# The feed-forward norm of a one-layer encoder: raw sums turned beside the output product, the root applied later

## The chip, the cores and the metric

The kernel runs on one core of a Trainium2 chip. The metric is the device time of one execution in microseconds (us). The engines are TensorE (PE, with its weight loads as PEld), VectorE (DVE), ScalarE (ACT), GpSimd (POOL) and SyncE (SP), which issues most DMAs. They run in parallel, each one its own instructions in order, and wait for each other by semaphores.

## The reference, cut to what matters

The input is one sequence of 512 tokens with 1024 features, in float32. One layer mixes tokens in three branches, merges these with gates, applies an output projection and adds the result to `x`. Then comes the part that the change touches:

```python
x = x + merged @ w_out[l]
h = rmsnorm(x, norm_ffn[l])            # y = x * rsqrt(mean(x*x) + EPS), times the norm's weight
gu = h @ ffn_w_gate_up[l]              # 1024 -> 2 * 2816
x = x + (jax.nn.silu(gu[..., :D_FF]) * gu[..., D_FF:]) @ ffn_w_down[l]
...
return rmsnorm(x, final_norm)
```

The factor rsqrt(...) is one number for each token, so it can be taken out of a product over features: (x * r) @ w equals r * (x @ w).

## The kernel before, in words

Every large product is made of three: an operand is split into a high part (`hi`, float32r) and the rest (`lo`), and `product` (L899) issues hi x hi, hi x lo and lo x hi into the same PSUM bank, at lines L901, L902 and L903. A PSUM bank holds 128 x 512 floats; there are eight.

**Weights.** They come in blocks of up to 1 MB. SP loads a block into one of three raw tiles (L672); ACT copies it as `w_hi` (in `A`, L1518), DVE subtracts to get `w_lo` (in `tt`, L1975). Both have two tiles each, so the split of a block can begin only when PE is done with the block before the last. On ACT and on DVE `prep(name)` is this step, and it stands at written-out places between the other work of the engine: the split of block n+1 stands at the head of the loop body of block n. PE waits for `w_lo` of a block with `need(name)` before it begins it.

**Output product.** `wo` has four blocks: two halves of 512 output features, and for each two parts `kk` of the contraction. A block has four token tiles t with 12 products each, 48 in all. Half 0 is in the banks 0 to 3, half 1 in 4 to 7, one bank for each token tile. When a bank is full, DVE adds it to `x1` (`residual`, L2540), tokens on partitions.

**Feed-forward norm.** For each token tile t, in turn: DVE adds the residual of half 1; ACT squares the 1024 features and sums them (`squares`); DVE forms the mean (L1994), ACT takes the square root, DVE forms the reciprocal with one Newton step (L2006, L2009, and `tt`), which gives `rstd[:, t]`; DVE scales the tile into `xs1` (L2560). PE turns (transposes) `xs1` in 128 x 128 pieces (`turn_x1`, L1472, 32 pieces) into eight banks, one for each group of 128 features. ACT and DVE split each bank into `hT_hi` and `hT_lo`, multiplying with the norm's weight (`split_T`, L1518 and L2019).

**Gate and up.** There are 22 weight blocks `gu`, f = 0 to 21, 48 products each: 24 give the gate bank `("g", f)`, 24 the up bank `("u", f)`, features on partitions and tokens along the bank. ACT applies silu to the gate bank (`gate_act`); DVE multiplies it into the up bank; ACT copies that as `act_hi`, DVE subtracts for `act_lo`.

**Down and end.** The down product sums over the 22 blocks into eight banks, tokens on partitions again; DVE adds each to `x1` (`add_glu`, L2573), and the final norm follows. POOL takes part in the end with a multiplication and is otherwise idle around the change, but for the load of `x` into `x1` (L881).

**What orders the work.** Nothing is scheduled by a planner: each engine's order is the order in which its block of the program is written. `psum_uses` (L122) gives each use of a bank its place; `claim` makes PE wait until the use before is released, `filled` and `released` make an engine wait for a bank.

Of the kernel before, what the change touches and what calls it, by code (L numbers as in the profile page):

```python
# [16 lines left out]
F32 = mybir.dt.float32  # L17
# [3 lines left out]
ALU = mybir.AluOpType  # L21
# [3 lines left out]
P = 128  # L25
# [96 lines left out]
def psum_uses():  # L122
# [149 lines left out]
    for k in range(KD):  # L272
        turn(("h2T", k), every)
    for f in range(NF):
        turn(("g", f), every)
        turn(("u", f), every)
    for half in range(2):
# [5 lines left out]
def hybrid_encoder_kernel(nc, tables, x, mem, positions, norm_mix, w_in, mla_q_norm, mla_w_uq, mla_kv_norm,  # L283
# [14 lines left out]
    with ctx:  # L298
# [27 lines left out]
        freq = put("freq", [P, ROPE // 2])  # L326
        rowsel = put("rowsel", [P, 10])
        block_fb = put("block_fb", [P, 2, 272])
        vcol = put("vcol", [P, NV])
# [103 lines left out]
        x1 = v("x1", [P, NT, D], 90)  # L433
        xs1 = v("xs1", [P, NT, D], 56)
        square3 = v("square3", [P, D], 72)
# [88 lines left out]
        merge_hi = sem("merge_hi")  # L524
        merge_lo = sem("merge_lo")
        glu_ready = sem("glu_ready")
        glu_hi = sem("glu_hi")
# [76 lines left out]

        ROOTS_BEFORE = {"x": 0, "mem": 2, "c": 3, "qk": 4, "o": 5, "ffn": 6, "final": NT + 6}

# [287 lines left out]
        def _(pe):  # L894
# [543 lines left out]
            for c in range(4):  # L1438
# [5 lines left out]
                for b in range(3):  # L1444
                    need(("br", c, b))
                    for j in range(2):
                        by_feature(("br", c, b, j), ("br", c, b), j * P, oT_hi[:, b], oT_lo[:, b], k_n=4)

            for half in range(2):
                for kk in range(2):  # L1450
                    if half == 0:

                        pe.wait_ge(merge_lo, 4 * (kk + 1))
                    need(("wo", half, kk))
                    wh, wl = hi(("wo", half, kk)), lo(("wo", half, kk))
                    for t in range(NT):
                        key = ("wo", half, t)
                        if kk == 0:
                            claim(pe, key)
                        for k in range(4):  # L1460
                            kg = 4 * kk + k
                            m = product(bank(key), mT_hi[:, kg, t * P:(t + 1) * P], mT_lo[:, kg, t * P:(t + 1) * P],
                                        wh[:, k, :], wl[:, k, :], kg == 0, kg == KD - 1)
                        if kk == 1:
                            m.then_inc(full(key), 1)
                    if kk == 0:
                        m.then_inc(w_part_used, 1)

            def turn_x1(k, t):
                if t == 0:  # L1470
                    claim(pe, ("h2T", k))
                m = pe.transpose(bank(("h2T", k))[:, t * P:(t + 1) * P], xs1[:, t, k * P:(k + 1) * P], ident[:, :])  # L1472
                if t == NT - 1:
                    m.then_inc(full(("h2T", k)), 1)


            for t in range(NT):
                pe.wait_ge(xs_ready, 2 * NT + NM + t + 1)
                for k in range(KD // 2):
                    turn_x1(k, t)  # L1480
            for k in range(KD // 2, KD):
                for t in range(NT):
                    turn_x1(k, t)
            for f in range(NF):
                need(("gu", f))
                by_feature(("g", f), ("gu", f), 0, hT_hi, hT_lo, source="h2T" if f == 0 else None)
                by_feature(("u", f), ("gu", f), P, hT_hi, hT_lo)
# [21 lines left out]
        def _(act):  # L1509
# [393 lines left out]
            for c in range(4):  # L1903
# [13 lines left out]
                for j in range(2):  # L1917
                    act.wait_ge(merge_sum, 2 * c + j + 1)
                    A(mT_hi[:, 2 * c + j, :], part[:, j, :]).then_inc(merge_hi, 1)
            for half in range(2):  # L1920
                for kk in range(2):
                    prep(after(("wo", half, kk)))
            root_tables()
            for t in range(NT):
                released(act, ("wo", 1, t))
                squares(x1[:, t, :], square3[:, :], small[:, 0, t:t + 1])
                root("ffn", small[:, 2, t:t + 1], small[:, 1, t:t + 1], t)
            for k in range(KD):
                split_T(("h2T", k), hT_hi[:, k, :], V_FFN + k)
            for f in range(NF):  # L1930
                prep(after(("gu", f)))
                filled(act, ("g", f))
                if f >= 2:
                    act.wait_ge(glu_ready, f - 1)
                ins = A(gate_act[:, f % 2, :], bank(("g", f)), ACT.Silu)
                ins.then_inc(free(("g", f)), 1)
                act.wait_ge(glu_ready, f + 1)
                A(act_hi[:, f, :], bank(("u", f))).then_inc(glu_hi, 1)
# [5 lines left out]
            def final_scale(t):  # L1944
                A(y_out[:, t, :], y_out[:, t, :], scale=rstd[:, t:t + 1]).then_inc(y_ready[t], 1)

# [19 lines left out]
        def _(dve):  # L1966
# [581 lines left out]
            for half in range(2):  # L2548
                for kk in range(2):
                    prep(after(("wo", half, kk)))  # L2550
                if half == 0:
                    dve.wait_ge(x1_landed, 16)
                for t in range(NT if half == 0 else 1):
                    residual(half, t)
            for t in range(NT):
                if t + 1 < NT:
                    residual(1, t + 1)
                dve.wait_ge(ssq_ready, NT + NM + t + 1)
                rsqrt("ffn", slice(t, t + 1), D, rstd[:, t:t + 1], t)
                dve.tensor_scalar(xs1[:, t, :], x1[:, t, :], rstd[:, t:t + 1], None, ALU.mult).then_inc(xs_ready, 1)  # L2560
            for k in range(KD):
                split_T(2 * KD + 4 + k, ("h2T", k), hT_hi[:, k, :], hT_lo[:, k, :], V_FFN + k)
            for f in range(NF):
                prep(after(("gu", f)))
                key = ("u", f)
                filled(dve, key)
# [6 lines left out]
            def add_glu(half, t):  # L2573

                key = ("down", half, t)
                filled(dve, key)
                xv = x1[:, t, 512 * half:512 * half + 512]
                tt(xv, xv, bank(key), ALU.add).then_inc(x2_ready, 1)

# [5 lines left out]
            def final_means(b):  # L2585
                dve.wait_ge(ssq_ready, 3 * NT + NM + 2 * b + 2)
                dve.scalar_tensor_tensor(out=small[:, 1, 2 * b:2 * b + 2], in0=small[:, 0, 2 * b:2 * b + 2], scalar=EPS,
# [5 lines left out]
            add_glu(1, 3)  # L2593
            root_of("final", slice(0, 2), rstd[:, 0:2], 0, rstd_final)
            final_means(1)
            root_of("final", slice(2, 4), rstd[:, 2:4], 1, rstd_final)
            dve.wait_ge(rstd_final, 2)
            dve.wait_ge(xw_ready, 2 * NT)
            for t in (2, 3):
                dve.tensor_scalar(y_out[:, t, :], y_out[:, t, :], rstd[:, t:t + 1], None, ALU.mult).then_inc(y_ready[t], 1)  # L2600

# [23 lines left out]
```

## Time and profile before

| what | value |
|---|---|
| time, median of 3 runs | 1078.17 us (1076.6 to 1078.98) |
| profiled execution: span, the only time that its page gives | 1077.6 us |
| PE busy | 1042.8 us (97%) |
| DVE busy | 522.1 us (48%) |
| ACT busy | 380.0 us (35%) |
| POOL busy | 135.0 us (13%) |
| mean granted TensorE clock | 0.991 |

The span runs from the first to the last instruction of the profiled execution. The granted clock is a share of 2.4 GHz: 1.00 is 2.4 and 0.50 is 1.2 GHz. In a timeline each row gives the start in us from the span's start, the length in us, the engine, the line, the operation, what it writes and reads, the count of instructions in the row (x16), and in brackets how long the engine was idle before it and what ended that. The length of a PE instruction contains its way through the array, so consecutive ones overlap: the distance of the starts is what one costs.

### The profile page before, as it was taken

Reading aid. Unit: us, or ns where it says so; the run is one execution under the profiler, and the core shown is the slowest. Engines: PE = TensorE matmul, PEld = TensorE weight load, DVE = VectorE, ACT = ScalarE, POOL = GpSimd, SP = SyncE. Lnnn points to the kernel's source line nnn. Section 1 sums busy time; section 2 is a strip of 40 time slices with the busy share of each in tenths; the row PEclk is TensorE's granted clock in tenths of the full one; section 3 lists DMA queues with packets and bytes.
Section 4 is the critical chain, followed back from the end, with each engine's and each line's share of the span. In section 5 each row is a group of like instructions: output and inputs, shape, how many; then the busy total and the mean of one; then the engine's idle time right before and its main releaser. Section 6 shows DMA issues by size and latency. Waiting matters only on the chain.

```text
span 1077.6 us, 14413 instructions
## 1 busy us (share of the span) xinstructions
PE 1042.8 (97%) x5926; PEld 867.7 (81%) x5926; DVE 522.1 (48%) x731; ACT 380.0 (35%) x570; POOL 135.0 (13%) x207
## 2 busy tenths in 40 slices
PE   8999999999989998999999999999999999999995
PEld 7889798856678897888888888778888888888884
DVE  6775446567666788464251525453333333322313
ACT  6535545654432212442232312343222222311312
POOL 4000000525763231000000000000000000000201
PEclk9999999999999999999999999999999999999998
DMA  8322320000100013114232336323333333233201
GB/s 294 127 80 87 117 69 2 1 1 11 21 12 1 2 40 118 59 40 137 78 106 70 118 98 215 98 63 94 95 101 89 107 82 113 79 117 109 90 17 78
DMA packets 104001, 87.18 MB, mean 81 GB/s; under 512 B 13110, under 2 KB 93698, under 8 KB 103937
## 3 DMA queue, kind: packets, MB, share of 16 engines
q1 hardware_dynamic: 102288, 81.80, 25.1%
q0 software_dynamic: 1488, 4.40, 1.1%
q8 instruction: 47, 0.77, 0.3%
q14 instruction: 18, 0.14, 0.0%
q10 hardware_dynamic: 160, 0.07, 0.0%
HBM read 83.64 MB, written 2.62 MB: 80 GB/s over the span
## 4 chain that ended last, share of the span: by engine, by line
PE 93%; DVE 4%; ACT 1%; issue 1%; DMA 0%; POOL 0%; DVEq 0%; ACTq 0%; POOLq 0%
PE psum L901 24%; PE psum L902 24%; PE psum L903 24%; PE psum L1206 2%; PE psum L1213 2%; PE psum L1226 1%; PE psum L1305 1%; PE psum L1361 1%; PE psum L1180 1%; PE psum L1349 1%; PE psum L1278 1%; PE psum L1335 1%; PE psum L1166 1%; PE psum L1100 1%; PE psum L1029 1%
## 5 line engine op out<-in xcount | busy, mean ns | idle before, releaser
L1975 DVE TENSOR_TENSOR w_lo<-w_raw,w_hi 128x2048 fp32r<-128x2048 f32 (+2 forms) x81 | 167.5, 2068 | 232.5 <-ACT w_hi L1518 232.5
L901 PE MATMUL psum<-hT_hi,w_hi 128*128 128x512 f32 (+1 forms) x712 | 278.1, 391 | 2.1 <-DVE hT_lo L2019 1.0
L903 PE MATMUL psum<-hT_hi,w_lo 128*128 128x512 f32 (+1 forms) x712 | 277.2, 389 | 0.0
L902 PE MATMUL psum<-hT_lo,w_hi 128*128 128x512 f32 (+1 forms) x712 | 277.0, 389 | 0.0
L1518 ACT ACTIVATE w_hi<-w_raw 128x2048 fp32r<-128x2048 f32 (+2 forms) x82 | 141.4, 1725 | 157.2 <-PE psum L903 145.0
L901 PEld LDWEIGHTS psum<-hT_hi,w_hi 128*128 128x128 f32 (+1 forms) x712 | 133.2, 187 | 31.3 <-issue 2.3
L903 PEld LDWEIGHTS psum<-hT_hi,w_lo 128*128 128x128 f32 (+1 forms) x712 | 133.2, 187 | 28.2
L902 PEld LDWEIGHTS psum<-hT_lo,w_hi 128*128 128x128 f32 (+1 forms) x712 | 133.3, 187 | 27.8
L1975 DVE TENSOR_TENSOR psum<-gate_act,psum 128x512 f32<-128x512 f32 x22 | 15.3, 696 | 119.4 <-PE psum L903 119.4
L901 PE MATMUL psum<-w_hi,act_hi 128*128 128x512 f32 x176 | 68.5, 389 | 0.0
L902 PE MATMUL psum<-w_lo,act_hi 128*128 128x512 f32 x176 | 68.5, 389 | 0.0
L903 PE MATMUL psum<-w_hi,act_lo 128*128 128x512 f32 x176 | 68.5, 389 | 0.0
L1518 ACT ACTIVATE act_hi<-psum 128x512 fp32r<-128x512 f32 x22 | 13.2, 600 | 122.6 <-DVE psum L1975 122.6
L2065 DVE SCALAR_TENSOR_TENSOR dnT<-psum,vcol,dnT 128x510 f32<-128x510 f32 (+1 forms) x48 | 36.0, 749 | 13.5 <-ACT dnT L1518 12.1
L1518 ACT ACTIVATE p_tok<-psum,smax 128x512 f32<-128x512 f32 (+1 forms) x48 | 29.6, 616 | 33.2 <-DVE smax L2299 24.6
L1518 ACT ACTIVATE sig<-psum 128x512 f32<-128x512 f32 x24 | 14.0, 599 | 76.4 <-PE psum L903 76.4
L901 PEld LDWEIGHTS psum<-w_hi,act_hi 128*128 128x128 f32 x176 | 33.0, 188 | 6.9
L903 PEld LDWEIGHTS psum<-w_hi,act_lo 128*128 128x128 f32 x176 | 33.0, 188 | 6.9
L902 PEld LDWEIGHTS psum<-w_lo,act_hi 128*128 128x128 f32 x176 | 33.0, 188 | 6.7
L901 PE MATMUL psum<-oT_hi,w_hi 128*128 128x512 f32 x96 | 37.3, 389 | 0.0
L902 PE MATMUL psum<-oT_lo,w_hi 128*128 128x512 f32 x96 | 37.3, 389 | 0.0
L903 PE MATMUL psum<-oT_hi,w_lo 128*128 128x512 f32 x96 | 37.3, 389 | 0.0
(311 smaller groups left out, 1577.5 us busy)
## 6 DMA issues: line engine op xcount, KB each, us to landing
w_raw<-in_w_in_dram SPq DMA_DIRECT2D x23, 1024.0 KB
w_raw<-in_ffn_w_gate_up_dram SPq DMA_DIRECT2D x44, 512.0 KB
w_raw<-in_ffn_w_down_dram SPq DMA_DIRECT2D x10, 1024.0 KB
w_raw<-in_mem_w_kv_dram SPq DMA_DIRECT2D x4, 1024.0 KB
w_raw<-in_w_out_dram SPq DMA_DIRECT2D x4, 1024.0 KB
x_tok<-in_x_dram SPq DMA_DIRECT2D x4, 512.0 KB, 5.6
w_raw<-in_w_branch_mla_dram SPq DMA_DIRECT2D x4, 512.0 KB
w_raw<-in_w_branch_dn_dram SPq DMA_DIRECT2D x4, 512.0 KB
```

The source lines that it names most:

```text
L901: pe.matmul(o, s_hi, m_hi, start=first, stop=False)
L902: pe.matmul(o, s_hi, m_lo, start=False, stop=False)
L903: return pe.matmul(o, s_lo, m_hi, start=False, stop=last)
L1029: pe.matmul(bank(key, P, cols), q_of(h)[:, t * P:(t + 1) * P], k_of(h), start=True, stop=True).then_inc(full(key), 1)
L1100: m = pe.transpose(bank(key, QK)[:, j * P:(j + 1) * P], qk_tok[:, t % 2, h * QK:(h + 1) * QK], ident[:, :])
L1166: pe.matmul(bank(key), lhs_rows[q, d, :], rhs_rows[q, d, p, :, :].rearrange("p j n -> p (j n)"), start=True, stop=True).then_inc(full(key), 1)
L1180: m = pe.matmul(bank(key)[:, j * P:(j + 1) * P], dnT[half, 4 + j, t * P:(t + 1) * P], rhs, start=True, stop=True)
L1206: pe.matmul(bank(key), qT[:, h, t * P:(t + 1) * P], kT[:, h, :], start=True, stop=True).then_inc(full(key), 1)
L1213: m = pe.transpose(bank(key)[:, k * P:(k + 1) * P], p_tok[:, n % 2, k * P:(k + 1) * P], ident[:, :])
L1518: return nc.scalar.activation(o, i, f, **kw)
L1975: return dve.tensor_tensor(o, a, b, op)
L2065: ins = dve.scalar_tensor_tensor(out=dnT[:, ct, a:b], in0=bank(key)[:, a + s:b + s], scalar=vcol[:, c:c + 1], in1=dnT[:, ct, a:b], op0=ALU ...
```

## The change

The residual sums are turned as they are, without the root:

- After the first block of half 1, PE turns the features of half 0 (`low_k`, 16 pieces). In the second block of half 1, after the 12 products of token tile t, it turns the features of half 1 (`high_k`) of tile t-1, four pieces. All eight turned groups use the banks 0 to 3.
- Gate/up block 0 is issued in parts: gate over `low_k`, then the last four turns, up over `low_k`, gate over `high_k`, up over `high_k`.
- The squares are taken in halves of 512 features. One root is taken for all four token tiles.
- After block 0, PE multiplies an all-over copy of `rstd` with the identity (`spread_rstd`, four small products), which gives a bank `rbc` with each token's root on all partitions. ACT copies it to SBUF.
- DVE multiplies each gate bank by `rbc` before ACT's silu. The up bank stays unscaled; the last residual add multiplies by `rstd[:, t]`.
- The low turned groups are split on ACT and DVE between the `prep` of the last `wo` block and that of `gu` 0, the high ones after the root.
- ACT copies `rbc`, and DVE waits for that copy, ahead of their loops over f.
- The final norm uses other columns of `rstd`.

```diff
@@ -270,10 +270,11 @@
         for t in range(NT):
             use(("wo", half, t), 4 * half + t)
     for k in range(KD):
-        turn(("h2T", k), every)
+        use(("h2T", k), k % 4)
+    use(("rbc",), 7)
     for f in range(NF):
-        turn(("g", f), every)
-        turn(("u", f), every)
+        use(("g", f), (2 * f + 4) % 8)
+        use(("u", f), (2 * f + 5) % 8)
     for half in range(2):
         for t in range(NT):
             use(("down", half, t), 4 * half + t)
@@ -325,6 +326,7 @@
         ones = put("ones", [P, P])
         freq = put("freq", [P, ROPE // 2])
         rowsel = put("rowsel", [P, 10])
+        rbc = at("rbc", [P, SEQ], F32, top[0])
         block_fb = put("block_fb", [P, 2, 272])
         vcol = put("vcol", [P, NV])
         pos_i = put("pos_i", [P, NT], I32)
@@ -431,7 +433,6 @@
         mT_lo = v("mT_lo", [P, KD, SEQ], 16, F32R)
 
         x1 = v("x1", [P, NT, D], 90)
-        xs1 = v("xs1", [P, NT, D], 56)
         square3 = v("square3", [P, D], 72)
         act_hi = v("act_hi", [P, NF, SEQ], 0, F32R)
         act_lo = v("act_lo", [P, NF, SEQ], 2 * NF, F32R)
@@ -523,6 +524,8 @@
         osplit_lo = sem("osplit_lo")
         merge_hi = sem("merge_hi")
         merge_lo = sem("merge_lo")
+        rstd_ffn = sem("rstd_ffn")
+        g_scaled = sem("g_scaled")
         glu_ready = sem("glu_ready")
         glu_hi = sem("glu_hi")
         x2_ready = sem("x2_ready")
@@ -602,7 +605,7 @@
                     (mla_q_norm[0], V_Q, 2), (mla_kv_norm[0], V_KV, 2)]
 
 
-        ROOTS_BEFORE = {"x": 0, "mem": 2, "c": 3, "qk": 4, "o": 5, "ffn": 6, "final": NT + 6}
+        ROOTS_BEFORE = {"x": 0, "mem": 2, "c": 3, "qk": 4, "o": 5, "ffn": 6, "final": 7}
 
         block = ctx.enter_context(nc.Block())
 
@@ -1446,6 +1449,16 @@
                     for j in range(2):
                         by_feature(("br", c, b, j), ("br", c, b), j * P, oT_hi[:, b], oT_lo[:, b], k_n=4)
 
+            def turn_x1(t, ks):
+                released(pe, ("wo", ks[0] // 4, t))
+                for k in ks:
+                    if t == 0:
+                        claim(pe, ("h2T", k))
+                    m = pe.transpose(bank(("h2T", k))[:, t * P:(t + 1) * P], x1[:, t, k * P:(k + 1) * P], ident[:, :])
+                    if t == NT - 1:
+                        m.then_inc(full(("h2T", k)), 1)
+
+            low_k, high_k = range(KD // 2), range(KD // 2, KD)
             for half in range(2):
                 for kk in range(2):
                     if half == 0:
@@ -1463,27 +1476,44 @@
                                         wh[:, k, :], wl[:, k, :], kg == 0, kg == KD - 1)
                         if kk == 1:
                             m.then_inc(full(key), 1)
+                        if (half, kk) == (1, 1) and t > 0:
+                            turn_x1(t - 1, high_k)
                     if kk == 0:
                         m.then_inc(w_part_used, 1)
-
-            def turn_x1(k, t):
-                if t == 0:
-                    claim(pe, ("h2T", k))
-                m = pe.transpose(bank(("h2T", k))[:, t * P:(t + 1) * P], xs1[:, t, k * P:(k + 1) * P], ident[:, :])
-                if t == NT - 1:
-                    m.then_inc(full(("h2T", k)), 1)
-
-
-            for t in range(NT):
-                pe.wait_ge(xs_ready, 2 * NT + NM + t + 1)
-                for k in range(KD // 2):
-                    turn_x1(k, t)
-            for k in range(KD // 2, KD):
+                    if (half, kk) == (1, 0):
+                        for t in range(NT):
+                            turn_x1(t, low_k)
+
+            def part_feature(key, f, c0, ks):
+                if ks[0] == 0:
+                    claim(pe, key)
+                wh, wl = hi(("gu", f)), lo(("gu", f))
+                for k in ks:
+                    released(pe, ("h2T", k))
+                    last = product(bank(key), wh[:, k, c0:c0 + P], wl[:, k, c0:c0 + P], hT_hi[:, k, :], hT_lo[:, k, :],
+                                   k == 0, k == KD - 1)
+                if ks[-1] == KD - 1:
+                    last.then_inc(full(key), 1)
+
+            def spread_rstd():
+                key = ("rbc",)
+                pe.wait_ge(rstd_ffn, 1)
+                claim(pe, key)
                 for t in range(NT):
-                    turn_x1(k, t)
-            for f in range(NF):
+                    m = pe.matmul(bank(key)[:, t * P:(t + 1) * P], rstd[:, t:t + 1].broadcast_to([P, P]), ident[:, :],
+                                  start=True, stop=True)
+                m.then_inc(full(key), 1)
+
+            need(("gu", 0))
+            part_feature(("g", 0), 0, 0, low_k)
+            turn_x1(NT - 1, high_k)
+            part_feature(("u", 0), 0, P, low_k)
+            part_feature(("g", 0), 0, 0, high_k)
+            part_feature(("u", 0), 0, P, high_k)
+            spread_rstd()
+            for f in range(1, NF):
                 need(("gu", f))
-                by_feature(("g", f), ("gu", f), 0, hT_hi, hT_lo, source="h2T" if f == 0 else None)
+                by_feature(("g", f), ("gu", f), 0, hT_hi, hT_lo)
                 by_feature(("u", f), ("gu", f), P, hT_hi, hT_lo)
             for half in range(2):
                 for f0 in range(0, NF, 4):
@@ -1917,19 +1947,29 @@
                 for j in range(2):
                     act.wait_ge(merge_sum, 2 * c + j + 1)
                     A(mT_hi[:, 2 * c + j, :], part[:, j, :]).then_inc(merge_hi, 1)
+            def ffn_squares(half, t):
+                released(act, ("wo", half, t))
+                squares(x1[:, t, 512 * half:512 * half + 512], square3[:, 512 * half:512 * half + 512],
+                        small[:, 0, NT * half + t:NT * half + t + 1], D ** -0.5)
+
             for half in range(2):
-                for kk in range(2):
-                    prep(after(("wo", half, kk)))
-            root_tables()
-            for t in range(NT):
-                released(act, ("wo", 1, t))
-                squares(x1[:, t, :], square3[:, :], small[:, 0, t:t + 1])
-                root("ffn", small[:, 2, t:t + 1], small[:, 1, t:t + 1], t)
-            for k in range(KD):
+                prep(after(("wo", half, 0)))
+                if half == 1:
+                    for k in range(KD // 2):
+                        split_T(("h2T", k), hT_hi[:, k, :], V_FFN + k)
+                prep(after(("wo", half, 1)))
+                if half == 1:
+                    root_tables()
+                for t in range(NT):
+                    ffn_squares(half, t)
+            root("ffn", small[:, 2, 0:NT], small[:, 1, 0:NT])
+            for k in range(KD // 2, KD):
                 split_T(("h2T", k), hT_hi[:, k, :], V_FFN + k)
+            filled(act, ("rbc",))
+            A(rbc[:, :], bank(("rbc",))).then_inc(free(("rbc",)), 1)
             for f in range(NF):
                 prep(after(("gu", f)))
-                filled(act, ("g", f))
+                act.wait_ge(g_scaled, f + 1)
                 if f >= 2:
                     act.wait_ge(glu_ready, f - 1)
                 ins = A(gate_act[:, f % 2, :], bank(("g", f)), ACT.Silu)
@@ -1942,7 +1982,7 @@
                         small[:, 0, NT * half + t:NT * half + t + 1], D ** -0.5)
 
             def final_scale(t):
-                A(y_out[:, t, :], y_out[:, t, :], scale=rstd[:, t:t + 1]).then_inc(y_ready[t], 1)
+                A(y_out[:, t, :], y_out[:, t, :], scale=rstd[:, 32 + t:33 + t]).then_inc(y_ready[t], 1)
 
             for half in range(2):
                 for f0 in range(0, NF, 4):
@@ -2546,22 +2586,26 @@
                 ins.then_inc(free(key), 1)
 
             for half in range(2):
-                for kk in range(2):
-                    prep(after(("wo", half, kk)))
+                prep(after(("wo", half, 0)))
+                if half == 1:
+                    for k in range(KD // 2):
+                        split_T(2 * KD + 4 + k, ("h2T", k), hT_hi[:, k, :], hT_lo[:, k, :], V_FFN + k)
+                prep(after(("wo", half, 1)))
                 if half == 0:
                     dve.wait_ge(x1_landed, 16)
-                for t in range(NT if half == 0 else 1):
+                for t in range(NT):
                     residual(half, t)
-            for t in range(NT):
-                if t + 1 < NT:
-                    residual(1, t + 1)
-                dve.wait_ge(ssq_ready, NT + NM + t + 1)
-                rsqrt("ffn", slice(t, t + 1), D, rstd[:, t:t + 1], t)
-                dve.tensor_scalar(xs1[:, t, :], x1[:, t, :], rstd[:, t:t + 1], None, ALU.mult).then_inc(xs_ready, 1)
-            for k in range(KD):
+            dve.wait_ge(ssq_ready, 3 * NT + NM)
+            dve.scalar_tensor_tensor(out=small[:, 1, 0:NT], in0=small[:, 0, 0:NT], scalar=EPS, in1=small[:, 0, NT:2 * NT],
+                                     op0=ALU.add, op1=ALU.add).then_inc(ms_ready, 1)
+            root_of("ffn", slice(0, NT), rstd[:, 0:NT], 0, rstd_ffn)
+            for k in range(KD // 2, KD):
                 split_T(2 * KD + 4 + k, ("h2T", k), hT_hi[:, k, :], hT_lo[:, k, :], V_FFN + k)
+            released(dve, ("rbc",))
             for f in range(NF):
                 prep(after(("gu", f)))
+                filled(dve, ("g", f))
+                tt(bank(("g", f)), bank(("g", f)), rbc[:, :], ALU.mult).then_inc(g_scaled, 1)
                 key = ("u", f)
                 filled(dve, key)
                 released(dve, ("g", f))
@@ -2575,7 +2619,8 @@
                 key = ("down", half, t)
                 filled(dve, key)
                 xv = x1[:, t, 512 * half:512 * half + 512]
-                tt(xv, xv, bank(key), ALU.add).then_inc(x2_ready, 1)
+                dve.scalar_tensor_tensor(out=xv, in0=bank(key), scalar=rstd[:, t:t + 1], in1=xv, op0=ALU.mult,
+                                         op1=ALU.add).then_inc(x2_ready, 1)
 
             for half in range(2):
                 for f0 in range(0, NF, 4):
@@ -2583,7 +2628,7 @@
                 for t in range(NT if half == 0 else 1):
                     add_glu(half, t)
             def final_means(b):
-                dve.wait_ge(ssq_ready, 3 * NT + NM + 2 * b + 2)
+                dve.wait_ge(ssq_ready, 4 * NT + NM + 2 * b + 2)
                 dve.scalar_tensor_tensor(out=small[:, 1, 2 * b:2 * b + 2], in0=small[:, 0, 2 * b:2 * b + 2], scalar=EPS,
                                          in1=small[:, 0, NT + 2 * b:NT + 2 * b + 2], op0=ALU.add, op1=ALU.add).then_inc(ms_ready, 1)
 
@@ -2591,13 +2636,13 @@
             add_glu(1, 2)
             final_means(0)
             add_glu(1, 3)
-            root_of("final", slice(0, 2), rstd[:, 0:2], 0, rstd_final)
+            root_of("final", slice(0, 2), rstd[:, 32:34], 0, rstd_final)
             final_means(1)
-            root_of("final", slice(2, 4), rstd[:, 2:4], 1, rstd_final)
+            root_of("final", slice(2, 4), rstd[:, 34:36], 1, rstd_final)
             dve.wait_ge(rstd_final, 2)
             dve.wait_ge(xw_ready, 2 * NT)
             for t in (2, 3):
-                dve.tensor_scalar(y_out[:, t, :], y_out[:, t, :], rstd[:, t:t + 1], None, ALU.mult).then_inc(y_ready[t], 1)
+                dve.tensor_scalar(y_out[:, t, :], y_out[:, t, :], rstd[:, 32 + t:33 + t], None, ALU.mult).then_inc(y_ready[t], 1)
 
 
 # ---- launch: one core; inputs and outputs as the reference has them ----
```

## Rows read from the trace of the kernel before

**Rows 1.** The page: busy time by engine, and the chain that ended last.

```profile
PE 1042.8 (97%) x5926; PEld 867.7 (81%) x5926; DVE 522.1 (48%) x731; ACT 380.0 (35%) x570; POOL 135.0 (13%) x207
...
PE 93%; DVE 4%; ACT 1%; issue 1%; DMA 0%; POOL 0%; DVEq 0%; ACTq 0%; POOLq 0%
```

**Rows 2.** Windows (stretch, length, busy of five engines, PEclk, DMA, GB/s) around the norm.

```profile
698.49:707.32 8.83, 5.47 (x34) 4.99 (x32) 6.66 (x20) 4.72 (x10) 0.00 (x0) 0.81 0.00 0
687.61:698.49 10.88, 10.88 (x49) 8.96 (x48) 7.25 (x18) 7.04 (x11) 0.00 (x0) 1.00 0.36 97
707.32:718.29 10.97, 10.97 (x51) 9.09 (x49) 5.11 (x6) 5.15 (x6) 0.00 (x0) 1.00 0.36 97
```

**Rows 3.** Timeline of PE between the output product and gate/up block 0.

```profile
698.49 1.03 PE L1472 MATMUL psum<-ident,xs 128*128 128x128 f32 x8
701.49 0.66 PE L1472 MATMUL psum<-ident,xs 128*128 128x128 f32 x4 [1.96 <-DVE xs L2560]
703.54 4.02 PE L1472 MATMUL psum<-ident,xs 128*128 128x128 f32 x20 [1.39 <-DVE xs L2560]
707.32 0.48 PE L901 MATMUL psum<-hT_hi,w_hi 128*128 128x512 f32 x1
```

**Rows 4.** Timeline of PE at another place: 16 turns between products.

```profile
468.21 1.91 PE L1434 MATMUL psum<-ident,o_tok 128*128 128x128 f32 x16
469.88 0.47 PE L901 MATMUL psum<-hT_hi,w_hi 128*128 128x512 f32 x1
470.19 0.39 PE L902 MATMUL psum<-hT_lo,w_hi 128*128 128x512 f32 x1
```

**Rows 5.** Timeline of PE: products that spread a reciprocal with the identity.

```profile
251.46 1.04 PE L1236 MATMUL psum<-ident,rinv 128*64 128x128 f32 x16
```

**Rows 6.** Timeline of ACT, from the turned banks to gate/up block 1.

```profile
704.05 4.74 ACT L1518 ACTIVATE hT_hi<-psum,vcol 128x512 fp32r<-128x512 f32 x8 [2.32 <-PE psum L1472]
708.63 1.96 ACT L1518 ACTIVATE w_hi<-w_raw 128x2048 fp32r<-128x2048 f32 x1
...
719.22 0.60 ACT L1518 ACTIVATE act_hi<-psum 128x512 fp32r<-128x512 f32 x1 [5.57 <-DVE psum L1975]
719.72 1.91 ACT L1518 ACTIVATE w_hi<-w_raw 128x2048 fp32r<-128x2048 f32 x1
```

**Rows 7.** Timeline of DVE, from the last output block to gate/up block 1.

```profile
689.81 2.29 DVE L1975 TENSOR_TENSOR w_lo<-w_raw,w_hi 128x2048 fp32r<-128x2048 f32 x1 [8.58 <-ACT w_hi L1518]
692.02 0.68 DVE L1975 TENSOR_TENSOR x<-x,psum 128x512 f32<-128x512 f32 x1
...
700.68 0.75 DVE L2560 TENSOR_SCALAR xs<-x,rstd 128x1024 f32<-128x1024 f32 x1
...
704.77 5.36 DVE L2019 SCALAR_TENSOR_TENSOR hT_lo<-psum,vcol,hT_hi 128x512 fp32r<-128x512 f32 x8 [1.29 <-ACT hT_hi L1518]
710.62 2.29 DVE L1975 TENSOR_TENSOR w_lo<-w_raw,w_hi 128x2048 fp32r<-128x2048 f32 x1 [0.49 <-ACT w_hi L1518]
...
721.66 2.29 DVE L1975 TENSOR_TENSOR w_lo<-w_raw,w_hi 128x2048 fp32r<-128x2048 f32 x1 [1.11 <-ACT w_hi L1518]
```

**Rows 8.** Windows around two spells of low clock, and an idle microsecond without one.

```profile
699.50:703.50 4.00, 0.68 (x5) 0.42 (x4) 3.15 (x13) 1.42 (x4) 0.00 (x0) 1.00 0.00 0
703.50:706.50 3.00, 2.96 (x14) 2.96 (x15) 1.73 (x3) 2.45 (x5) 0.00 (x0) 0.50 0.00 0
706.50:707.30 0.80, 0.80 (x8) 0.80 (x7) 0.80 (x2) 0.80 (x2) 0.00 (x0) 0.75 0.00 0
...
424.00:427.00 3.00, 3.00 (x14) 3.00 (x15) 2.93 (x6) 1.91 (x1) 0.00 (x0) 0.50 0.48 170
...
306.00:307.00 1.00, 0.00 (x0) 0.00 (x0) 0.96 (x2) 0.60 (x2) 0.83 (x3) 1.00 0.00 0
```

**Rows 9.** DVE groups by form: line, operation, count, busy us and mean ns.

```profile
L2019 DVE SCALAR_TENSOR_TENSOR hT_lo<-psum,vcol,hT_hi 128x512 fp32r<-128x512 f32 x16 | 10.7, 744 | 1.8 <-ACT hT_hi L1518 1.8
...
L1975 DVE TENSOR_TENSOR x<-x,psum 128x512 f32<-128x512 f32 x16 | 10.7, 685 | 17.0 <-PE psum L903 17.0
```

## The prediction

> **What bounds the kernel now.** I read the page's busy times and chain first, then the windows around the feed-forward norm, then the timelines of the three engines there. TensorE is busy 97% of the span and carries 93% of the chain that ended last [rows 1], so a change counts only where it alters what TensorE does or waits for. The windows show where it does not work: the last output block (48 products) takes 10.88 us, 0.227 each, gate/up block 0 takes 10.97, and between them lie 8.83 us without a product [rows 2]. The PE timeline shows what fills them: 32 turns, and idle times of 1.96 and 1.39 us in which a turn waits for DVE's scaled `xs1`, that is for residual, squares, root and scaling of one token tile at a time [rows 3]. The last 20 turns ran 4.02 us because the granted clock was 0.50 (1.2 GHz) for 3 us and 0.75 on average for 0.8 more, 3.4 us low in all, after a stretch in which PE was busy 0.68 of 4.0 us [rows 8].
>
> **What goes.** The 8.83 us, plus 0.08 for the longer first product at 707.32 [rows 3]: 8.91 us. Scaling, and three of the four root chains, vanish from DVE and ACT.
>
> **Turns among the products.** At full clock 16 turns between products cost 469.88 - 468.21 = 1.67, and the product behind them steps 0.31 (to 470.19) instead of 0.23: 1.75 us [rows 4]. Four turns: 4 x 0.104 + 0.08 = 0.5. So 16 low ones cost 1.75 and four groups of four 2.0.
>
> **A wait in the last output block.** Start the clock at 687.61, where that block began before [rows 2]. The turns end at 689.36, two tiles of it (24 products, 5.44) at 694.80. The next turn needs `x1` with the residual of (half 1, tile 0). On DVE that residual now stands behind four splits and the w_lo of gate/up 0, whose w_hi on ACT stands behind four splits of ACT. The splits start when the first bank is full, after 13 turns, about 689.16. ACT's eight took 704.05 to 708.63, 0.573 each [rows 6], so w_hi starts at 691.45; w_lo 1.94 later (719.72 to 721.66 [rows 6, 7]); the residual 2.21 after that and 0.68 long [rows 7], seen by PE 0.06 later (as 700.68 + 0.75 was at 701.49 [rows 7, 3]): 696.34. PE idles 1.54 us.
>
> **Through gate/up 0.** 696.34 + 0.5 + 2.72 + 0.5 + 2.72 + 0.5 = 703.28 ends the output block. Then g low 2.72, turns 0.5, and u low, g high, u high 8.16: 714.66. Nothing waits here. Tile 3's products end at 702.78 and its residual a microsecond later, against its turns at 706.0. The high splits follow those turns (about 706.8) at 0.573 (ACT) and 0.67 (DVE, 5.36 for 8 [rows 7]), the last ready near 710.3, against 711.3 when g high asks for it. The root chain ends before that, covered by eight microseconds of products; without them it would cost about 2, the step from one tile's turns to the next before (701.49 to 703.54 [rows 3]). The high turns use the banks of the low ones, needed at 696.3 and free at 689.16 + 0.72 + 2.68 = 692.6, by DVE's lag behind ACT (704.05 to 704.77 [rows 6, 7]) and four splits.
>
> **Spreading the root, and the wait behind it.** Four small products: the nearest row is 16 in 1.04 with half the columns [rows 5], 0.05 each; a turn of full width is 0.104. Bounds 0.2 and 0.8; I take 0.5, from the turn, which has the same shape. They issue from 714.66 on, and the last ends about 0.58 later, at 715.24 (three steps of 0.104 and its own 0.27). Now the queues matter. ACT's copy of `rbc` waits for them, and **ACT's w_hi of gate/up 1 stands behind that copy; DVE's w_lo of it stands behind a wait for the same copy.** Before, ACT made that w_hi at 708.63 and DVE ended w_lo at 710.62 + 2.29 = 712.91, 5.4 us before PE asked at 718.29 [rows 6, 7, 2]. Now: copy at 715.27, w_hi 0.50 later (719.22 to 719.72 [rows 6]), w_lo 1.94 later at 717.71, 2.29 long, 0.06 to PE: gate/up 1 starts at 720.06. PE idles 720.06 - 715.1 = 4.9 us. Behind the waiting PE stand all later products; behind waiting ACT and DVE only the weights and the gate product.
>
> **Sum without the clock.** 1.75 + 2.0 + 1.54 + 0.5 + 4.9 = 10.7 comes for 8.91 that goes: +1.8, the same as 720.06 against 718.29.
>
> **The clock.** Five idle microseconds exceed any idle stretch before which the rows show 1.00; one empty microsecond at 306 left it at 1.00 [rows 8]. After 699.5 to 703.5 it fell, and stayed 3.4 us low; 424 to 427 is a second such spell [rows 8]. The products after the wait run through it at half rate, so 3.4 us do the work of 1.7. Bounds: 0 (the spell falls inside the idle time) and 2.7 (it begins in it and lasts two thirds longer). I take +1.7, nearest to the spell at 703.5. The Trainium skill, "TensorE: Matmul & The Clock Gate", Part 1, advises otherwise: "For modeling, the ramp penalty is <1% of a typical kernel span; don't fit to a specific cold count." By it the term is left out and the sum stays +1.8; no row settles which holds at this place, the spells in rows 8 speak for keeping it.
>
> **What costs nothing.** Eight squares of 512 for four of 1024 lie on ACT beside products. The 22 scalings of the gate product by `rbc` cost DVE about 0.69 each (a tensor operation of that size from PSUM, 685 ns [rows 9]), 15 us; in each 10.9 us block DVE ends w_lo 5.7 us in (721.66 + 2.29 - 718.29 [rows 7, 2]), scaling at 6.4, and the result is not wanted before the block ends; without that cover 0.7 a block. PSUM banks move, but the last gate/up pair leaves the banks of the first down products, no new wait. SP's load into the slot of gate/up 1 moves from 712.9 to 720.0, seven of the three blocks (33 us) it has. The residual with scale is a SCALAR_TENSOR_TENSOR, 744 against 685 ns [rows 9]; only the last is on the path: +0.06. POOL's queue is not touched before the end.
>
> So +1.8 + 1.7 = +3.5 on the profiled execution, 1077.6 to 1081.1. Its span is the only time the page gives; the median of the runs is 1078.17, 0.6 above it, which I take as lying outside the change: 1078.17 + 3.5 = **1081.7**. A measurement here can tell about 0.2%, 2.2 us, from no change.
>
> **The rivals.** *The clock is no cost* (20%): the same two waits, but the spell is spent in idle time. For it: the granted clock survives some idle. Against: this idle is longer than any in rows 3 and 8. +1.8, 1080.0, no change. The Trainium skill's advice quoted above would come out here.
> *Two spells* (17%): the 1.54 us wait also drops the clock, or the one after 715 lasts longer. For it: 1.96 and 1.39 us of idle with four turns between them were enough. Against: 1.54 stands alone between products. +3.5 + 1.7 = +5.2, 1083.4.
> *The weights are not late* (7%), the other side: the place is PE's first product of gate/up 1; its price is 4.9 us. It decides if ACT begins that w_hi more than 4.9 us before PE ends gate/up 0, before about 710.8, as it did at 708.63. For it: the raw weights are there, ACT is free from about 709. Against: in the order of the changed queue the copy comes first and it needs PE's last products of that block. Then 5.8 comes for 8.91: -3.1, 1075.1.
>
> **How the numbers follow.** The forecast has 56%: +2.7 to +4.3, almost all above 0.2%; 3 of the 56 below. Slower: 53 + 17 = 70%; same: 20 + 3 = 23%; faster: 7%. The range runs from 1079.2 (no clock cost, 0.8 less in the waits) to 1084.2 (two spells and 0.8 more); outside it lie the faster case and the edges of both others, some 15 to 18%. The forecast's own range is 1080.9 to 1082.5.
>
> **What would show it.** Right: no idle time by `xs` but one of about 1.5 us before a turn, released by DVE's residual; one of about 4.9 us before the first product of gate/up 1, released by DVE's w_lo; a granted clock of 0.50 in the slices behind it; DVE's in-place tensor product at 22 more. Wrong: gate/up 1 starting without idle time (then the kernel is faster), a stall inside gate/up 0 (a split came late), or idle time in later gate/up blocks (the scaling delays the weights).

## The result, and the profile after

The changed kernel took 1081.83 us in the median of six runs (1081.55 to 1083.72), the kernel before in the same set 1078.13. The ratio is 1.0036, with an interval of 1.0024 to 1.0048: slower by 3.7 us. The forecast was 1081.7, slower.

The page of the changed kernel, busy times and chain, beside [rows 1]:

```profile
PE 1042.0 (96%) x5934; PEld 866.8 (80%) x5934; DVE 532.0 (49%) x731; ACT 381.4 (35%) x576; POOL 135.2 (13%) x207
...
PE 92%; DVE 3%; ACT 2%; issue 1%; DMA 1%; POOL 0%; SPq 0%; DVEq 0%; ACTq 0%; POOLq 0%
```

PE has as much work as before, and DVE ten microseconds more that do not show in the chain. What changed is what PE waits for. The waits of PE from 680 to 730 us (who waited for whom, us in total, times, longest):

```profile
PE psum L904 <- DVE w_lo L2015: 4.9, 1, 4.9
PE psum L1457 <- DVE x L2015: 1.5, 1, 1.5
```

No wait for `xs` is left [rows 3]. Two others stand in their place. The timeline of PE shows where (start, length, engine, line, operation, count, and in brackets the idle time before it):

```profile
685.76 1.91 PE L1457 MATMUL psum<-ident,x 128*128 128x128 f32 x16
687.42 0.48 PE L904 MATMUL psum<-w_hi,mT_hi 128*128 128x512 f32 x1
...
694.58 0.66 PE L1457 MATMUL psum<-ident,x 128*128 128x128 f32 x4 [1.46 <-DVE x L2015]
695.00 0.47 PE L904 MATMUL psum<-w_hi,mT_hi 128*128 128x512 f32 x1
...
712.90 1.05 PE L1503 MATMUL psum<-ident,rstd 128*128 128x128 f32 x8
718.83 0.61 PE L904 MATMUL psum<-hT_hi,w_hi 128*128 128x512 f32 x1 [4.88 <-DVE w_lo L2015]
719.24 0.63 PE L905 MATMUL psum<-hT_lo,w_hi 128*128 128x512 f32 x1
```

The 16 turns take 1.66 us and nothing is wrong with them. The first four high turns wait 1.46 us. After the spread PE waits 4.88 us, and the products behind that start 0.41 to 0.43 apart, where 0.23 is the usual step. The two queues that PE waits for, first ACT's timeline, then DVE's:

```profile
689.68 1.93 ACT L1548 ACTIVATE w_hi<-w_raw 128x2048 fp32r<-128x2048 f32 x1
...
713.99 0.60 ACT L1548 ACTIVATE rbc<-psum 128x512 f32<-128x512 f32 x1 [7.00 <-PE psum L1503]
714.49 1.90 ACT L1548 ACTIVATE w_hi<-w_raw 128x2048 fp32r<-128x2048 f32 x1
```

```profile
691.64 2.29 DVE L2015 TENSOR_TENSOR w_lo<-w_raw,w_hi 128x2048 fp32r<-128x2048 f32 x1 [0.81 <-ACT w_hi L1548]
693.85 1.28 DVE L2015 TENSOR_TENSOR x<-x,psum 128x512 f32<-128x512 f32 x2
...
716.49 2.29 DVE L2015 TENSOR_TENSOR w_lo<-w_raw,w_hi 128x2048 fp32r<-128x2048 f32 x1 [8.48 <-ACT w_hi L1548]
```

ACT stood idle for 7.00 us ahead of the copy, with the weights of gate/up 1 next in its queue; DVE stood 8.48 us. Before, ACT's `w_hi` of gate/up 1 started at 708.63 [rows 6], here at 714.49. The windows (length, busy time of PE, PEld, DVE, ACT, POOL, granted clock, DMA share, GB/s) price the pieces:

```profile
685.76:718.83 33.07, 26.73 (x137) 22.11 (x135) 13.65 (x21) 14.92 (x23) 0.00 (x0) 1.00 0.12 32
718.83:731.47 12.64, 12.64 (x49) 10.28 (x49) 4.94 (x5) 3.59 (x4) 0.00 (x0) 0.86 0.61 167
731.47:742.35 10.88, 10.88 (x50) 9.01 (x48) 4.36 (x4) 3.00 (x3) 0.00 (x0) 1.00 0.34 96
719.00:722.00 3.00, 3.00 (x8) 2.34 (x9) 1.60 (x3) 1.74 (x3) 0.00 (x0) 0.51 0.66 188
```

From the low turns to gate/up 1 it is 33.07 us, where before 30.68 lay between the same two places (687.61 to 718.29 [rows 2]): +2.4. Gate/up 1 takes 12.64 at a mean clock of 0.86, the next block 10.88 at 1.00 again.

For the comparisons below one measure is useful, because it leaves out what varies between executions elsewhere: the **stretch** from the first low turn (before: from the first product of the last output block) to the first product of gate/up 2, in the one profiled execution of each kernel. The end of it in the kernel before is read from this window of its gate/up 1:

```profile
718.29:729.17 10.88, 10.88 (x49) 9.01 (x48) 3.68 (x3) 3.00 (x3) 0.00 (x0) 1.00 0.35 96
```

The stretch is 729.17 - 687.61 = 41.56 us before and 731.47 - 685.76 = 45.71 us after, +4.15. The spans of these two executions differ by 2.4 only (1077.6 and 1080.0), since the changed one reached the norm 1.85 us earlier, in work that the change does not touch.

### The profile page after: what moved, and what is told of

Read it like the earlier page. It is cut to its first block, busy times and chain, and to the rows that moved or that the text cites. A ratio compares the mean times of both kernels' runs of the same rounds, so it can differ in the third digit from the quotient of the medians.

```text
span 1080.0 us, 14443 instructions
## 1 busy us (share of the span) xinstructions
PE 1042.0 (96%) x5934; PEld 866.8 (80%) x5934; DVE 532.0 (49%) x731; ACT 381.4 (35%) x576; POOL 135.2 (13%) x207
## 4 chain that ended last, share of the span: by engine, by line
PE 92%; DVE 3%; ACT 2%; issue 1%; DMA 1%; POOL 0%; SPq 0%; DVEq 0%; ACTq 0%; POOLq 0%
PE psum L904 24%; PE psum L905 24%; PE psum L906 24%; PE psum L1209 2%; PE psum L1216 1%; PE psum L1229 1%; PE psum L1308 1%; PE psum L1364 1%; PE psum L1183 1%; PE psum L1352 1%; PE psum L1281 1%; PE psum L1338 1%; PE psum L1169 1%; DVE w_lo L2015 1%; PE psum L1103 1%
```

## The experiments

Two theories of the 4.9 us: the **order of the queues** (the weights stand behind the copy of `rbc`, and that behind PE's last products of the block), with a low clock as its consequence; against it, that the added work (turns, spread, scaling) is dear in itself. All ratios are to the kernel before, on the same chip in the same set. Experiments 1 to 4 are one set, 5 to 8 another; the changed kernel was timed in the second, not in the first. A low **spell** is a stretch in which the granted clock is 0.50.

**1. Weights first.** On ACT and DVE the split of gate/up 1 goes ahead of `rbc`.

```diff
+            prep(after(("gu", 0)))
             filled(act, ("rbc",))
...
+            prep(after(("gu", 0)))
             released(dve, ("rbc",))
...
             for f in range(NF):
-                prep(after(("gu", f)))
+                if f > 0:
+                    prep(after(("gu", f)))
```

> The changed kernel with the weights of gate/up 1 split ahead of the copy of rbc on ACT and ahead of the wait for it on DVE. Theory (the order of these two queues holds the weights back, 4.88 us, and the clock spell behind it costs 1.5 to 1.7): no idle time before gate/up 1, no 0.50 slices there, 1081.8 - 6.5 = 1075.3, ratio to the kernel before 0.9974. Rival (the spread, the turns and the scaling are dear in themselves, and the wait only shows the first of several): the idle time moves to the next gate/up block or stays over 2 us, 1079 to 1082, ratio 1.001 to 1.003. Rival (no cost of the clock): 1076.9, ratio 0.9989.

Measured: 1075.02 us against 1077.12, ratio 0.9981 (0.9973 to 0.9990); stretch 723.42 - 684.47 = 38.95. The one wait of PE that is left from 670 to 730 us, and ACT's timeline:

```profile
PE psum L1457 <- DVE x L2017: 1.4, 1, 1.4
```

```profile
705.57 1.94 ACT L1548 ACTIVATE w_hi<-w_raw 128x2048 fp32r<-128x2048 f32 x1
712.70 0.60 ACT L1548 ACTIVATE rbc<-psum 128x512 f32<-128x512 f32 x1 [5.20 <-PE psum L1503]
```

The same operations in another order on two engines turn a loss into a gain; ACT still idles 5.20 us for `rbc`, but the weights that PE waited for are no longer behind it. The stretch is 6.76 us shorter than after the change (45.71 - 38.95), 6.5 was expected; without a cost of the clock it would have been 4.88. The timed interval alone does not separate these two, since it holds both 0.9974 and 0.9989. The wait did not move to the next block.

**2. Residual first.** DVE's residual of (half 1, tile 0) goes ahead of the w_lo of gate/up 0.

```diff
                     for k in range(KD // 2):
                         split_T(2 * KD + 4 + k, ("h2T", k), hT_hi[:, k, :], hT_lo[:, k, :], V_FFN + k)
+                    residual(half, 0)
                 prep(after(("wo", half, 1)))
...
-                for t in range(NT):
+                for t in range(half, NT):
                     residual(half, t)
```

> The changed kernel with DVE's residual of (half 1, tile 0) ahead of the w_lo of gate/up 0. Theory (the wait of 1.46 us in the last output block is this residual's place in DVE's queue): that wait is gone, the wait before gate/up 1 stays 4.9 us, 1081.8 - 1.5 = 1080.3, ratio 1.0021. Rival (the wait goes back to the splits on ACT, or the tile after it waits in its place): idle time of over 0.7 us stays at the turns, 1081 to 1082, ratio 1.003.

Measured: 1081.13 us, ratio 1.0035 (1.0022 to 1.0048); stretch 731.51 - 686.40 = 45.11. The wait is gone, as expected: the only one from 680 to 730 is this, and DVE's timeline shows why:

```profile
PE psum L904 <- DVE w_lo L2015: 4.9, 1, 4.9
```

```profile
691.39 0.67 DVE L2015 TENSOR_TENSOR x<-x,psum 128x512 f32<-128x512 f32 x1
692.28 2.29 DVE L2015 TENSOR_TENSOR w_lo<-w_raw,w_hi 128x2048 fp32r<-128x2048 f32 x1 [0.22 <-ACT w_hi L1548]
```

But the time did not follow: the ratio is that of the changed kernel (1.0036), the expected 1.0021 lies just below the interval, and of 1.46 us the stretch gave 0.6. The rival's time came out, but not by its mechanism, for no idle time is left at the turns. The windows of this execution:

```profile
718.00:723.00 5.00, 5.00 (x12) 3.94 (x13) 2.50 (x4) 2.99 (x3) 0.00 (x0) 0.50 0.74 209
...
717.82:731.51 13.69, 13.69 (x49) 11.04 (x49) 4.93 (x5) 3.59 (x4) 0.00 (x0) 0.79 0.56 154
```

The wait of 4.88 us is the same to a hundredth, but the low clock behind it lasted longer, and gate/up 1 took 13.69 instead of 12.64. That this is what hid the gain is tested in experiments 3 and 6.

**3. The long wait filled.** PE issues 18 products that nobody uses while it would wait.

```diff
             spread_rstd()
+            claim(pe, ("g", 2))
+            for i in range(18):
+                pe.matmul(bank(("g", 2)), hT_hi[:, 0, 0:P], hT_hi[:, 1, :], start=True, stop=True)
             for f in range(1, NF):
```

> The changed kernel with 18 products of 512 columns added on PE after the spread, into a bank that the third gate block overwrites later; they fill 4.1 of the 4.9 us in which PE waits, and nothing waits for them. Theory (the spell at 0.50 follows the idle time and costs 1.6 us of products): the granted clock stays 1.00 after 718, gate/up 1 begins at the same distance from the last output block (33.1 us) and ends 1.6 us earlier, 1080.2, ratio 1.0020. Rival (the clock is no cost, or falls whatever PE does): 1081.8, ratio 1.0035.

Measured: 1080.36 us, ratio 1.0033 (1.0021 to 1.0045); stretch 728.56 - 684.46 = 44.10. The windows of the filled wait and of gate/up 1:

```profile
712.40:717.50 5.10, 4.37 (x21) 3.29 (x19) 2.30 (x2) 3.68 (x3) 0.00 (x0) 1.00 0.00 0
717.54:728.56 11.02, 11.02 (x48) 9.12 (x49) 4.85 (x5) 3.60 (x4) 0.00 (x0) 1.00 0.63 177
```

From the low turns to gate/up 1 it is 717.54 - 684.46 = 33.08 us, the 33.07 of the changed kernel, so the wait is as long as it was; but the clock stays at 1.00 and gate/up 1 takes 11.02 instead of 12.64. The low clock cost 1.6 us of products in the traced execution, as expected. The timed ratio does not show it: the expected 1.0020 lies just below its interval, and the rival's 1.0035 inside. With five runs the interval is 2.6 us wide, more than the 1.6 that are looked for; experiment 6 has the better test in time.

**4. Both orders mended** (the edits of 1 and 2 together).

> Both reorderings, weights of gate/up 1 ahead of rbc and the residual ahead of the weights of gate/up 0. Theory: neither wait, no spell, 1081.8 - 6.5 - 1.5 = 1073.8, ratio 0.9960: the 8.9 us of the gap before the change, less 32 turns (3.6) and the spread (0.9). Rival (one of the two waits returns when the other goes): 1075 to 1077, ratio 0.997 to 0.999.

Measured: 1074.12 us against 1077.12, ratio 0.9973 (0.9963 to 0.9982). It beats both kernels. The window from the low turns to gate/up 2:

```profile
684.21:721.50 37.29, 37.29 (x185) 31.24 (x184) 18.59 (x25) 18.42 (x27) 0.00 (x0) 1.00 0.24 67
```

PE is busy in all of the 37.29 us, 4.27 fewer than before and 8.42 fewer than after the change. The timed gain, 3.0 us, is below the 4.3 of the stretch, and the 0.9960 of the theory lies outside its interval. Neither wait came back in the trace, so the rival's mechanism is not seen, though its ratio came out. The traced execution is the fastest of the twelve (1071.75 us, at a mean granted clock of 0.996; the slowest two took 1076.24 and 1076.33 at 0.991 and 0.992), so the trace shows its fastest case; where the others lost time is not shown.

**5. The changed kernel again**, the base of the second set.

> The changed kernel itself once more, as the base of this set. Theory and rival alike: 4.9 us of idle time before gate/up 1, a spell at 0.50 behind it of 3 to 7 us, ratio to the kernel before 1.0035 (1.002 to 1.005).

Measured: 1081.67 us against 1077.71, ratio 1.0036 (1.0020 to 1.0052); stretch 729.95 - 684.33 = 45.62. The result repeats, with gate/up 1 in this window:

```profile
717.40:729.95 12.55, 12.55 (x49) 10.25 (x49) 4.94 (x5) 3.59 (x4) 0.00 (x0) 0.87 0.61 168
```

**6. Residual first and the long wait filled** (the edits of 2 and 3).

> The residual ahead of the weights of gate/up 0, and 18 added products that fill the wait before gate/up 1. The residual alone took its 1.46 us of waiting out of the trace, and the time did not follow. Theory (the low spell after the long wait lasted longer in that run and took it back: 2.7 us of products lost against 1.6): with the wait filled there is no spell, so both gains show, stretch from the low turns to gate/up 2 at 45.7 - 1.5 - 1.6 = 42.6 us, ratio 1.0010. Rival (the 1.46 us are taken back elsewhere, by a later wait): 44.1 us as with the filled wait alone, ratio 1.0025 to 1.0033.

Measured: 1078.66 us, ratio 1.0006 (0.9997 to 1.0015); stretch 729.54 - 687.13 = 42.41, where 42.6 was expected and 44.1 by the rival. Its two parts, up to gate/up 1 and gate/up 1 itself:

```profile
687.13:718.53 31.40, 30.63 (x156) 25.43 (x154) 13.65 (x21) 14.81 (x23) 0.00 (x0) 1.00 0.12 35
718.53:729.54 11.01, 11.01 (x48) 9.12 (x49) 4.84 (x5) 3.60 (x4) 0.00 (x0) 1.00 0.63 178
```

With the clock held up the residual's 1.46 us show in the stretch (44.10 - 42.41 = 1.69). In the time the two edits together give 1081.67 - 1078.66 = 3.0 us against experiment 5 of the same set, what 1.5 and 1.6 add up to. So the low clock took the residual's gain in the traced execution of experiment 2. Of the other four runs of that experiment no spell was seen, as they were not traced.

**7. Spread earlier.** PE's spread goes ahead of the products over the high features; ACT and DVE keep the order of the change.

```diff
             part_feature(("u", 0), 0, P, low_k)
+            spread_rstd()
             part_feature(("g", 0), 0, 0, high_k)
             part_feature(("u", 0), 0, P, high_k)
-            spread_rstd()
```

> The changed kernel with PE's four products that spread the root ahead of the gate product over the high features, not behind the whole block; the order of ACT and DVE is the change's. Theory (the copy of rbc comes late only because PE's products for it come last, and the weights queue behind it): copy 5.4 us earlier, w_lo of gate/up 1 ready about 0.5 us before PE asks, no idle time, no spell, 1.0975 - 1.1 as the weights-first kernel: stretch 39 us, ratio 0.998. Rival (the root is late, or PE waits for it): idle time of over 1 us at the spread or at gate/up 1, ratio 1.000 to 1.003.

("1.0975 - 1.1" in it is a slip of writing; the stretch and the ratio are what was expected.) Measured: 1075.95 us, ratio 0.9978 (0.9970 to 0.9987); stretch 723.82 - 684.87 = 38.95, equal to that of experiment 1. ACT's timeline:

```profile
707.66 0.60 ACT L1548 ACTIVATE rbc<-psum 128x512 f32<-128x512 f32 x1 [1.56 <-PE psum L1503]
708.16 1.91 ACT L1548 ACTIVATE w_hi<-w_raw 128x2048 fp32r<-128x2048 f32 x1
```

The copy still stands ahead of the weights, but it is let go earlier (22.79 us after the first low turn, against 28.23 after the change: 5.4, as expected), and the wait of PE is gone. Two edits on different engines, with the same work as the change, remove the same loss: its cause is that order, and neither the spread nor the copy is dear where nothing waits behind it.

**8. No scaling of the gate banks.** DVE's 22 multiplications by `rbc` are left out, and ACT reads the gate bank when it is full.

```diff
-                filled(dve, ("g", f))
-                tt(bank(("g", f)), bank(("g", f)), rbc[:, :], ALU.mult).then_inc(g_scaled, 1)
...
-                act.wait_ge(g_scaled, f + 1)
+                filled(act, ("g", f))
```

> The changed kernel without DVE's 22 multiplications of the gate banks by rbc: the gate product stays without its root, ACT reads it as soon as it is full. Theory (they lie beside products and cost nothing): ratio 1.0035, as the changed kernel in this set within 0.001, each gate/up block from the third on 10.88 us in both. Rival (they delay the weights or the activation in each block): up to 22 x 0.7 = 15 us less, ratio down to 0.990.

Measured: 1081.67 us, ratio 1.0037 (1.0023 to 1.0052), within 0.0001 of experiment 5. Its gate/up 2 takes 742.80 - 731.92 = 10.88 us, like that of the changed kernel, and from 725 to 1060 us PE waits for nothing in either trace. The scaling costs nothing that can be seen here; the rival's 15 us are out by far. The wait before gate/up 1 is 4.88 us again, but the low spell was longer, with 0.50 from 717 to 723:

```profile
718.89:731.92 13.03, 13.03 (x49) 10.60 (x50) 3.53 (x3) 2.99 (x3) 0.00 (x0) 0.84 0.58 162
```

## Why the prediction was right, point by point

- **What goes** (8.91 us): right. The waits for `xs` are gone, and with both orders mended PE works without a pause through the whole stretch (experiment 4).
- **Turns among the products**: 16 in 1.66 us, as the row of the other 16 said [rows 4]; four in 0.35 + 0.08 against the 0.5 taken.
- **The wait in the last output block**: 1.54 forecast, 1.46 measured, and its cause, the residual's place on DVE, shown by experiment 2.
- **The wait behind the spread**: 4.9 forecast, 4.88 measured; the queue order as its cause shown by experiments 1 and 7. This was the term that decided the sign, and it could be read from the code and four rows [rows 2, 6, 7].
- **The spread itself**: too small. I took 0.5, and it came out as eight instructions for the four products, 1.05 long; the copy of `rbc` starts 1.09 us after the first of them, not 0.61. The bounds of 0.2 and 0.8 did not hold it either. The row that the forecast started from already had the sign of it and was misread: the 16 instructions of [rows 5] are not 16 products but 8, for `spread_sums` issues eight for a token tile at L1236, 32 in all, and the trace of the kernel before has 64 instructions at that line. A turn is one instruction, so 0.104 was about the price of half a product; why such a product is two, no run shows. This is 0.5 of the 0.6 by which the way to gate/up 1 was longer than forecast (33.07 against 32.45).
- **The clock**: +1.7 forecast, 12.64 - 11.02 = 1.6 measured, shown by experiments 3 and 6. It varies: over the same 11.02, gate/up 1 took 1.5 us more in experiment 5, 2.0 in experiment 8 and 2.7 in experiment 2, the upper bound. The Trainium skill, "TensorE: Matmul & The Clock Gate", Part 1, puts the ramp's penalty at under 1% of a typical span, and the trace agrees (1.6 of 1080 us); but leaving it out of the model, as the prediction read that advice, would have given +1.8 us, and the term was nearly half of the 3.7.
- **What costs nothing**: the scaling, by experiment 8. The final residual costs 746 ns as a SCALAR_TENSOR_TENSOR, against 685 as an addition, the forecast's 0.06. From DVE's groups by form after the change:

```profile
L2015 DVE TENSOR_TENSOR psum<-psum,rbc 128x512 f32<-128x512 f32 x22 | 15.4, 699 | 0.7 <-PE psum L906 0.7
...
L2622 DVE SCALAR_TENSOR_TENSOR x<-psum,rstd,x 128x512 f32<-128x512 f32 x8 | 5.7, 746 | 11.6 <-PE psum L906 11.6
```

- **The sum**: +3.5 forecast; +4.15 in the stretch and +3.7 in the time. The terms' errors are the spread (+0.5) and small ones of both signs. That 1081.7 and 1081.83 agree to 0.1 us is luck: the stretch was 0.7 us off, and the six runs of the changed kernel alone lie up to 2.2 us apart. Of the rival of two spells, the first did not come (the granted clock is 1.00 from 685.76 to 718.83); a longer one behind the second wait came in the traced executions of experiments 2 and 8. The rival of weights that are not late came true only where an edit made them early, and gave 2.6 us in the stretch and 2.1 in the time (experiment 1), with 3.1 forecast for it.

## What to carry to other kernels

When work is moved off the critical path, follow each engine's queue past the place to which it moves: here a 0.6 us copy that waits for PE was put ahead of weights that PE waits for, and though 8.9 us went, the time grew by 3.7. Put what the next stage needs ahead of a wait for a result of the present one, or let that result come earlier: moving the weights up on ACT and DVE did it, and so did one moved line on PE. Count the low clock behind a new long wait as a cost of its own, since it can hide the gain of another mend, as in experiment 2.

## What was not expected of the hardware

The same wait was followed by low spells of different length in different executions: behind 4.88 us of idle time, gate/up 1 took from 12.55 to 13.69 us in four traces. What differs is how much of the spell falls on products: the clock was 0.50 from 720 to 722 in the changed kernel, after the wait, and from 717 to 723 in experiments 2 and 8, where the spell began inside the wait. The edit of 8 does not touch that place, so a long spell comes without the edit of 2 too. And an idle time of 3.31 us earlier in the kernel, which no edit touches, is sometimes followed by a low clock and sometimes not: in five of the ten traces it was 1.00 from 421 to 428, in the other five it fell. The 16 products behind it, in experiment 1 and then in experiment 6:

```profile
422.23 2.05 PE L1338 MATMUL psum<-state,dnT 128*128 128x128 f32 x16 [3.31 <-DVE attT L2017]
```

```profile
422.27 3.78 PE L1338 MATMUL psum<-state,dnT 128*128 128x128 f32 x16 [3.31 <-DVE attT L2018]
```

In the first the granted clock from 420 to 424 was 1.00, in the second from 421 to 427 it was 0.50. That is 1.7 us of difference at these 16 products, and 2.6 by the seventh product behind them (which starts at 425.51 and 428.12): between executions, in one place, as much as the effects studied here.
